# Twelve matmuls ahead of TensorE's program and one-element activations ahead of ScalarE's table switches, in a hybrid S5, pooling and SwiGLU block on eight cores

## The chip, the cores and the metric

One Trainium2 chip, all eight cores, each with 64 of the 512 positions. The metric is the device time of one execution on the slowest core, in microseconds (us), as a median over executions.

## The reference

One residual block on x of 512 x 2048, float32, and a final norm:

```
h = rms_norm(x); [u | v] = h @ w_in
y_ssm  = diagonal complex state-space scan of u, + D u, gelu -> g * sigmoid(g @ w_glu + b_glu)
y_pool = trailing-window means of v minus v, per-group matmul, scale
x = x + concat(y_ssm, y_pool) @ w_out
x = x + (silu(h2 @ w_gate) * (h2 @ w_up)) @ w_down      with h2 = rms_norm(x)
return rms_norm(x)
```

## The kernel before

Each core reads all weights, some 190 MB, as tiles of 128 x 2048 float32 (1 MB), through one queue that SyncE issues (`load(n)`, line 450). The list `STREAM` fixes their order. A tile goes into a slot of `raw` (4 slots early on, up to 20 once other buffers have been given up), and `load` waits until the slot's last user is done (line 394 for a tile that TensorE used, line 392 for one that ScalarE squared). `block.sync` starts with the constants `cs`, the 80 nearest rows of x (`near`), the first weight tile and the first two quarters of x (`xs`).

TensorE works in the order `PE_ORDER`, with small jobs set between the tiles by `place`. Its first job is `xp` (line 1302): sixteen float32 matmuls of 80 x 128 on 256 columns that pool x, for the v half of the input projection. The results go in pairs through four banks of PSUM. Pair 5 and the later ones wait until ScalarE has copied out the pair that is four earlier (`pe.wait_ge(xp_out, ...)`, copy on line 557). Then come the u tiles (lines 1408 to 1410): three matmuls in the fp32r format on 512 columns for each block and row tile, from a high and a low part of weights and of x. ScalarE makes the high parts (`hi`, line 498, and `x_hi`, line 505), VectorE the low ones (`lo`, line 841, and `x_lo`, line 847). v tiles (line 1279) stand between the u tiles. After them follow the state-space mixer (C on line 1355, Z on line 1346, B u on line 1331), the output projection and the GLU (line 1256), and eleven rounds of gate, up and down tiles (line 1256 too).

A line of `halves` or of the v job issues two matmuls of 64 columns of the array each, which run side by side. Each float32 matmul is two MATMUL records in the trace.

ScalarE's order is written out by hand. It starts with `near sq` (line 545, Square with a row sum), `near root` (line 549, Sqrt), `hi(0)`, `x_hi(0)`, `pms` (line 552, the scaled pooling matrix that `xp` needs), `x_hi(1)`, `hi(1)`, `trig` (lines 541 and 542, Sin), and then the eight copies of `xp`. A switch of function set is an ACT_TABLE_LOAD that the compiler puts directly in front of the first function that needs it, and in the trace it bears that function's line. VectorE prepares the mixer's parameters from `cs`, in the order `parameters_step`, `near_mean_square` (line 970), `parameters_until_phase`, `near_root` (lines 853 to 861), `lo(0)`, `x_lo(0)`, and so on.

Later on ScalarE has the GELUs (line 594), the copy of the GLU sums (line 607), their sigmoid (line 611), the squares and the root of the second norm (lines 616 and 620), the SiLUs (line 628) with a copy of the transposed product between two of them (line 635), and at the end the squares and the root of the last norm (lines 712 and 715).

Of the kernel before, what the change touches and what calls it, by code (L numbers as in the profile page):

```python
# [35 lines left out]
NW = 512  # L36
# [46 lines left out]
def slot4(k):  # L83

    return k // 4 * 4 + k % 2 * 2 + k % 4 // 2
# [29 lines left out]
def emit(nc, xT, x_near, x_rows, x_own, weights, small, blocks, c_raw_in, norm_final, out):  # L115
    f32, f32r, i32 = mybir.dt.float32, mybir.dt.float32r, mybir.dt.int32
    ALU, ACT, AX = mybir.AluOpType, mybir.ActivationFunctionType, mybir.AxisListType
# [6 lines left out]
    def at(name, shape, dt, offset):  # L124
        size = 4
        for n in shape[1:]:
            size *= n
        assert base + offset + size <= end, (name, offset, size)
        return nc.alloc_sbuf_tensor_at(name, shape, dt, offset=base + offset)
# [18 lines left out]
    def keep(name, shape, dt=f32):  # L148
        size = 4
        for n in shape:  # L150
            size *= n
        t = at(name, [P, *shape], dt, top[0])
        keep_at[name] = top[0]
        top[0] += (size + 31) // 32 * 32
        assert top[0] <= R_HI
        return t

    cs = keep("consts", [C_SMALL])
# [17 lines left out]
    lsprev = keep("lsprev", [2, RK])  # L176
    lstmp = keep("lstmp", [2, RK])
    y_sb = keep("y_sb", [2, OWN])
    gain, gffn = cs[:, C_GAIN:C_GAIN + KT], cs[:, C_GFFN:C_GFFN + KT]
    ident = cs[:, C_ID:C_ID + P]  # L180

# [50 lines left out]
    with ctx:  # L232
        ps = ctx.enter_context(nc.psum_tensor("ps", [P, 8, 512], f32))

        def sem(name):
            return ctx.enter_context(nc.semaphore(name))
# [4 lines left out]
        cs_full = sem("consts_full")  # L241
# [2 lines left out]
        xo_full = sem("x_own_full")  # L244
        gf_full = sem("final_gain_full")
        out_stored = sem("out_stored")
        h_hi = sem("x_hi_done")
        h_lo = sem("x_lo_done")
        hi_done = sem("w_hi_half_tile_done")
# [139 lines left out]
        def wait_tile(eng, n):  # L389

            if STREAM[n][0] == "rows":
                eng.wait_ge(rows_sq, ROW_ORDER.index(STREAM[n][1]) + 1)
            else:
                eng.wait_ge(w_used, USED_COUNT[n])
# [11 lines left out]
        def wait_chunk_used(eng, c):  # L406

            if c % 2:
                wait_tile(eng, U_TILES[c // 2])
            else:  # L410
                eng.wait_ge(half_used, c // 2 + 1)
# [76 lines left out]

        @block.scalar
        def _(act):  # L490
            def hi(c):

                n = U_TILES[c // 2]
                act.wait_ge(raw_full[RAW_SLOT[n]], 16 * RAW_USE[n])
                if c > 2:
                    wait_chunk_used(act, c - 3)
                cols = slice(2 * NW * (c % 2), 2 * NW * (c % 2) + 2 * NW)
                nc.scalar.copy(w_hi[c % 3][:, :], raw[RAW_SLOT[n]][:, cols]).then_inc(hi_done, 1)  # L498
# [137 lines left out]
                        .then_inc(F_rdy, 1)  # L636

            small_act("near sq", 0)
            small_act("near root", 0)  # L640
            hi(0)
# [51 lines left out]
            rho(3)  # L693
            small_act("gelu", 2)
            small_act("gelu", 3)
            small_act("gl", 0)
            small_act("sg", 0)
            small_act("gl", 1)
            small_act("sg", 1)
            small_act("rsq", 0)  # L700
            small_act("rsq", 1)
            small_act("root2", 0)
            for i in range(FB):
                small_act("silu", i)
                small_act("F", i)

            for b in range(2):
# [92 lines left out]

        @block.gpsimd
        def _(gp):
            gp.wait_ge(xp_done, 8)
            nc.gpsimd.memset(cf[:, :, :, :], 0.0).then_inc(cf_zero, 1)
            wait_tile(gp, V_DONE)
            gp.wait_ge(cf_rdy, 2)
            nc.gpsimd.memset(U[0:OWN, U_INDEX[3], :], 0.0).then_inc(u_cleared, 1)
            gp.wait_ge(gf_full, 32)
            gp.wait_ge(fin_rdy, 1)  # L810
            nc.gpsimd.tensor_tensor(gres[:, :], res_row[:, 0, :], gfin[:, 0, :], mult).then_inc(gres_rdy, 1)
# [437 lines left out]
        def _(pe):  # L1249
            mm = nc.tensor.matmul  # L1250
# [133 lines left out]
            def between(n, s):  # L1384
                for kind, r in after.get((n, s), ()):
                    small_pe(kind, r)

            for n in PE_ORDER:
                kind, a, b = STREAM[n]
                between(n, -1)  # L1390
                if kind != "u":
                    wait_weights(pe, n)
                if kind == "u":
                    for s in range(4):
                        kt, c = 4 * b + s, 2 * U_TILES.index(n) + s // 2
                        if s % 2 == 0:
                            pe.wait_ge(lo_done, c + 1)
                        if a == 0:
                            pe.wait_ge(h_lo, kt + 1)
                        w, wl = w_hi[c % 3][:, NW * (s % 2):NW * (s % 2) + NW], w_lo[RAW_SLOT[n]][:, NW * s:NW * s + NW]  # L1400
                        for blk in range(4):
                            if a == 1 and kt == 0:
                                pe.wait_ge(u_out[blk], 1)
                                if blk == 3:
                                    pe.wait_ge(own_out, 1)
                            ts_ = slice(P * blk, P * blk + P)
                            o = ps[:, blk, :]
                            mm(o, H_hi[:, kt, ts_], w, start=kt == 0, stop=False)  # L1408
                            mm(o, H_hi[:, kt, ts_], wl, start=False, stop=False)  # L1409
                            ins = mm(o, H_lo[:, kt, ts_], w, start=False, stop=kt == KT - 1)  # L1410
                            if s % 2 and blk == 3:
                                ins.then_inc(w_used if s == 3 else half_used, 1)
                            between(n, 4 * s + blk)
                    continue
                if kind == "out":
                    if a == 8:
                        wait_u_out(pe, 1)
                        pe.wait_ge(own_out, 2)
                    if a in (0, 4):
                        pe.wait_ge(m_rdy, a // 4 + 1)  # L1420
                    for b in range(2):
                        ins = halves(b, pmx[:, slot4(a - 8), :] if a >= 8 else u_ownT[:, a, :],
                                     raw[RAW_SLOT[n]][:, 2 * NW * b:2 * NW * b + 2 * NW], a == 8, a == 7)
                        if b:
                            ins.then_inc(w_used, 1)
                        elif a == 7:
                            ins.then_inc(out_done, 1)
                        if b == 0:
                            between(n, 1)
                elif kind == "glu":  # L1430
                    pe.wait_ge(g_rdy, 2 * b + 2)
                    if a == 0 and b == 0:
                        wait_u_out(pe, 1)
                        pe.wait_ge(own_out, 2)
                    for s in range(4):

                        ins = halves(2 + a, g_f[:, 4 * b + s, :], raw[RAW_SLOT[n]][:, NW * s:NW * s + NW],
                                     b == 0 and s == 0, b == 1 and s == 3)
                        if s < 3:
                            between(n, s)  # L1440
                elif kind in ("gate", "up"):
                    bank = (2 if kind == "gate" else 4) + a % 2
                    if b == 0 and a > 1:
                        pe.wait_ge(silu_done if kind == "gate" else ff_rdy, a - 1)
                    if kind == "gate" and a == 0 and b % 2 == 0:
                        wait_emptied(pe, ("jres", b // 2))
                    for s in range(4):
                        kt = 4 * b + s
                        ins = halves(bank, H2[:, slot8(kt), :], raw[RAW_SLOT[n]][:, NW * s:NW * s + NW],
                                     kt == 0, kt == KT - 1)  # L1450
                elif kind == "down":
                    if b == 0:
                        pe.wait_ge(F_rdy, a + 1)
                    for c in range(2):
                        ins = halves(c, F[a % 2][:, slot4(b), :], raw[RAW_SLOT[n]][:, 2 * NW * c:2 * NW * c + 2 * NW],
                                     a == 0 and b == 0, n == TILES - 1)
                        if n == TILES - 1:
                            ins.then_inc(down_done, 1)
                if kind != "out" and n < TILES - 1:
                    ins.then_inc(w_used, 1)  # L1460
                between(n, 3)
# [112 lines left out]
```

## Time and profile before

| | us |
|---|---|
| median of 3 runs | 647.45 (643.09 to 650.27) |
| the profiled execution's own time | 644.58 |
| span of its slowest core (core 2) | 643.0 |
| spans of all eight cores | 632.6 to 643.0 |

The rows below are of this one execution and of core 2 where nothing else is said. The span goes from a core's first to its last instruction; the execution's own time has 1.6 us more around it. PEclk is the mean granted TensorE clock of a stretch as a share of 2.4 GHz, so 0.50 is the level of 1.2 GHz. "idle before" in brackets is the engine's idle time directly ahead of an instruction, with what ended it.

### The profile page before, as it was taken

To read this page: it belongs to the slowest core of one execution; us is meant where nothing else is said; L and a number is where in the kernel's file an instruction comes from. 1 tells how busy PE (TensorE), PEld (TensorE's weight loads), DVE (VectorE), ACT (ScalarE), POOL (GpSimd) and SP (SyncE) were. 2 spreads that over 40 slices of the span, in tenths; PEclk is the share of its full clock that TensorE was granted. 3 is DMA by queue.
4 is the path that set the end of the run, shared out by engine and by line. 5 is a ranking of instruction groups with operands and counts; after the bars stand their busy time and mean duration, and the time that the engine had idled before them with its cause. 6 is when DMAs were issued, how large, how long until landed. Compare 5 with 4: busy or idle time off the path is not lost.

```text
span 643.0 us, 8233 instructions; the slowest of 8 cores (632.6 to 643.0 us)
## 1 busy us (share of the span) xinstructions
PE 495.5 (77%) x3154; PEld 298.0 (46%) x3154; DVE 192.0 (30%) x453; ACT 91.1 (14%) x149; POOL 3.8 (1%) x7
## 2 busy tenths in 40 slices
PE   0899997999989539999997777776666666767663
PEld 0666776788754423664543342433333232433421
DVE  3876886688888740200000000000000000000001
ACT  3742364111221001200000000000000000000002
POOL 0010000000000000000000000000000000000000
PEclk9999997997989859988888888888999999898997
DMA  8968965065699999999999999999999999999981
GB/s 244 339 247 289 336 202 173 2 208 184 209 308 314 330 345 320 328 341 341 347 346 339 326 343 341 348 345 323 342 342 344 345 342 328 344 341 341 346 288 47
DMA packets 26646, 190.80 MB, mean 297 GB/s; under 512 B 2976, under 2 KB 2976, under 8 KB 3744
## 3 DMA queue, kind: packets, MB, share of 16 engines
q1 hardware_dynamic: 26608, 190.28, 87.9%
q8 instruction: 26, 0.43, 0.3%
q14 instruction: 12, 0.10, 0.1%
HBM read 189.74 MB, written 0.52 MB: 296 GB/s over the span
## 4 chain that ended last, share of the span: by engine, by line
SPq 39%; PE 36%; DMA 13%; DVE 6%; issue 3%; ACT 2%; DVEq 0%; ACTq 0%
SPq L450 39%; PE ps L1256 14%; DMA raw<-weights 12%; PE ps L1408 4%; PE ps L1409 4%; PE ps L1410 4%; PE ps L1331 3%; PE ps L1302 2%; PE ps L1346 2%; PE ps L1279 2%; DMA near<-x_near 1%; PE ps L1310 1%; ACT U L535 1%; DVE lam L758 1%; DVE lam L733 1%
## 5 line engine op out<-in xcount | busy, mean ns | idle before, releaser
L1256 PE MATMUL ps<-raw,H 128*64 128x256 f32 x1408 | 185.7, 417 | 59.3 <-DMA raw<-weights 59.3
L1256 PEld LDWEIGHTS ps<-raw,H 128*64 128x64 f32 x1408 | 116.4, 148 | 132.2 <-issue 92.1
L1256 PE MATMUL ps<-raw,F 128*64 128x512 f32 x352 | 92.7, 652 | 32.4 <-DMA raw<-weights 32.2
L1156 DVE SCALAR_TENSOR_TENSOR fr<-ps,fin,sl 128x256 f32<-128x256 f32 x11 | 5.3, 484 | 343.4 <-PE ps L1256 343.4
L1256 PEld LDWEIGHTS ps<-raw,F 128*64 128x64 f32 x352 | 26.4, 144 | 85.6 <-issue 85.2
L1408 PE MATMUL ps<-w_hi,H_hi 128*128 128x512 f32 x128 | 53.7, 419 | 0.0
L1409 PE MATMUL ps<-w_lo,H_hi 128*128 128x512 f32 x128 | 51.4, 401 | 0.0
L1410 PE MATMUL ps<-w_hi,H_lo 128*128 128x512 f32 x128 | 51.0, 398 | 0.0
L635 ACT COPY F<-ps 128x256 f32<-128x256 f32 x11 | 4.1, 372 | 182.6 <-PE ps L1264 182.6
L1408 PEld LDWEIGHTS ps<-w_hi,H_hi 128*128 128x128 f32 x128 | 25.1, 196 | 7.8 <-issue 2.3
L1302 PE MATMUL ps<-pms,near 80*128 80x256 f32 x32 | 14.0, 638 | 18.4 <-ACT pms L552 18.4
L628 ACT ACTIVATE sl<-ps,fin 128x256 f32<-128x256 f32 x11 | 5.2, 473 | 157.6 <-PE ps L1256 157.5
L1410 PEld LDWEIGHTS ps<-w_hi,H_lo 128*128 128x128 f32 x128 | 24.9, 194 | 5.5
L1409 PEld LDWEIGHTS ps<-w_lo,H_hi 128*128 128x128 f32 x128 | 25.1, 196 | 4.8
L498 ACT CAST w_hi<-raw 128x1024 fp32r<-128x1024 f32 x16 | 16.4, 1045 | 43.2 <-PE ps L1410 27.1
L841 DVE TENSOR_TENSOR w_lo<-raw,w_hi 128x1024 fp32r<-128x1024 f32 x16 | 19.4, 1224 | 9.1 <-ACT w_hi L498 7.9
L1302 PEld LDWEIGHTS ps<-pms,near 80*128 80x128 f32 x32 | 10.6, 335 | 21.1 <-issue 18.4
L1331 PE MATMUL ps<-u_ownT,bb 32*128 32x64 f32 x128 | 18.9, 291 | 1.3
L1331 PEld LDWEIGHTS ps<-u_ownT,bb 32*128 32x128 f32 x128 | 16.9, 202 | 5.3 <-issue 5.3
L1256 PE MATMUL ps<-raw,pmx 128*64 128x512 f32 x64 | 17.0, 680 | 1.4 <-ACT U L535 1.4
L1279 PE MATMUL ps<-raw,XP 128*64 128x256 f32 x128 | 15.4, 384 | 1.5 <-DMA raw<-weights 1.5
L1256 PE MATMUL ps<-raw,u_ownT 128*64 128x512 f32 x64 | 14.2, 595 | 1.1 <-DVE u_ownT L1128 1.1
(164 smaller groups left out, 352.9 us busy)
## 6 DMA issues: line engine op xcount, KB each, us to landing
raw<-weights SPq DMA_DIRECT2D x169, 1024.0 KB, 33.0
xs<-xT SPq DMA_DIRECT2D x4, 1024.0 KB, 14.7
raw<-x_rows SPq DMA_DIRECT2D x4, 1024.0 KB, 10.2
bb<-blocks SPq DMA_DIRECT2D x1, 1536.0 KB, 13.8
near<-x_near SPq DMA_DIRECT2D x1, 640.0 KB, 7.1
c_in<-c_in SPq DMA_DIRECT2D x1, 512.0 KB, 11.4
res_row<-x_own SPq DMA_DIRECT2D x1, 512.0 KB, 12.9
gfin<-norm_final SPq DMA_DIRECT2D x2, 256.0 KB, 13.6
```

Of the source, the lines that this page charges most:

```text
L450: sp.dma_start(raw[slot][:, :], src).then_inc(raw_full[slot], 16)
L498: nc.scalar.copy(w_hi[c % 3][:, :], raw[RAW_SLOT[n]][:, cols]).then_inc(hi_done, 1)
L535: nc.scalar.activation(U[rows, U_INDEX[b], :], ps[rows, b, :], ACT.Copy, scale=rtok[rows, b:b + 1]) \
L841: nc.vector.tensor_tensor(w_lo[slot][:, cols], raw[slot][:, cols], w_hi[c % 3][:, :].bitcast(f32), sub) \
L1256: ins = mm(ps[OWN * h:OWN * h + OWN, bank, at_:at_ + n], stationary, moving[:, n * h:n * h + n], start=first, stop=last)
L1279: ins = mm(ps[OWN * h:OWN * h + OWN, 4, 256 * half:256 * half + 256], XP[:, kt, OWN * (2 * half + h):OWN * (2 * half + h) + OWN], raw[RAW_ ...
L1302: ins = mm(ps[:, 4 + k // 2 % 4, 256 * (k % 2):256 * (k % 2) + 256], near[:, P * k:P * k + P], pms[:, :], start=True, stop=True)
L1331: ins = mm(ps[:, 6 + c, OWN * k:OWN * k + OWN], bb[rows, o + P * n:o + P * n + P], u_ownT[rows, n, :], start=True, stop=True)
L1346: ins = mm(ps[64 * q:64 * q + 64, 4 + c, 64 * k:64 * k + 64], lamT[:, c, k, 64 * q:64 * q + 64], U[:, :, col:col + GCH], start=True, stop= ...
L1408: mm(o, H_hi[:, kt, ts_], w, start=kt == 0, stop=False)
L1409: mm(o, H_hi[:, kt, ts_], wl, start=False, stop=False)
L1410: ins = mm(o, H_lo[:, kt, ts_], w, start=False, stop=kt == KT - 1)
```

## The change

It adds a one-element buffer `scratch`, which GpSimd sets to 1.0 and announces, and a helper with which ScalarE applies a function to that element:

```diff
+    scratch = keep("scratch", [1])
+        scratch_rdy = sem("act_scratch_cleared")
 @block.scalar
+            def table_set(f):
+                nc.scalar.activation(scratch[:, :], scratch[:, :], f)
...
+            act.wait_ge(scratch_rdy, 1)
+            table_set(ACT.Sqrt)
             small_act("near sq", 0)
             small_act("near root", 0)
...
             small_act("gelu", 2)
             small_act("gelu", 3)
+            table_set(ACT.Sigmoid)
             small_act("gl", 0)
             small_act("sg", 0)
             small_act("gl", 1)
             small_act("sg", 1)
+            table_set(ACT.Sqrt)
             small_act("rsq", 0)
             small_act("rsq", 1)
             small_act("root2", 0)
+            table_set(ACT.Silu)
             for i in range(FB):
                 small_act("silu", i)
                 small_act("F", i)
+            table_set(ACT.Sqrt)
 @block.gpsimd
+            nc.gpsimd.memset(scratch[:, :], 1.0).then_inc(scratch_rdy, 1)
             gp.wait_ge(xp_done, 8)
 @block.tensor
+            pe.wait_ge(cs_full, 16)
+            for _ in range(12):
+                mm(ps[:, 7, :], ident, cs[:, 0:NW], start=True, stop=True)
             for n in PE_ORDER:
```

`ident` is the 128 x 128 identity inside `cs`, and `NW` is 512. The twelve float32 matmuls write bank 7 of PSUM, and nobody reads what they write. The loads of the Sin set (line 541), of the Sqrt set at `root` (line 567) and of the GELU set (line 594) are not touched.

## Rows read from the trace of the kernel before

**Rows 1.** The page: busy us by engine (share of the span); the last chain by engine

```profile
PE 495.5 (77%) x3154; PEld 298.0 (46%) x3154; DVE 192.0 (30%) x453; ACT 91.1 (14%) x149; POOL 3.8 (1%) x7
...
SPq 39%; PE 36%; DMA 13%; DVE 6%; issue 3%; ACT 2%; DVEq 0%; ACTq 0%
```

**Rows 2.** Windows by stage: length, busy of five engines, PEclk, DMA share, GB/s

```profile
40.00:54.00 14.00, 14.00 (x91) 9.35 (x91) 11.59 (x38) 3.05 (x3) 0.00 (x0) 1.00 0.65 237
...
218.00:234.00 16.00, 1.52 (x64) 1.27 (x63) 12.86 (x24) 0.31 (x1) 0.00 (x0) 0.67 1.00 345
...
260.00:308.00 48.00, 48.00 (x345) 27.32 (x347) 2.23 (x9) 4.46 (x7) 0.00 (x0) 0.85 1.00 344
```

**Rows 3.** The chain that ended last, first 33 us: start, us, what

```profile
1.52 7.07 DMA near<-x_near
...
8.66 1.28 ACT L545
9.96 2.01 ACT near_sqs L545 x2
...
17.74 0.52 ACT pms L552
18.25 0.14 issue
18.39 13.99 PE ps L1302 x32
32.38 0.43 PE ps L1408
```

**Rows 4.** Timeline of the first 46 us: start, us, engine, line, instruction

```profile
4.64 0.18 DVE L832 TENSOR_SCALAR par<-consts 128x32 f32<-128x32 f32 x1 [4.64 <-DMA consts<-small]
...
14.61 2.56 ACT L505 ACTIVATE H_hi<-xs,consts 128x512 fp32r<-128x512 f32 x4 [1.17 <-DMA xs<-xT]
...
18.75 2.56 ACT L505 ACTIVATE H_hi<-xs,consts 128x512 fp32r<-128x512 f32 x4 [0.50 <-DMA xs<-xT]
...
23.81 3.00 ACT L557 ACTIVATE XP<-ps,consts 128x256 f32<-128x256 f32 x8
...
34.74 0.63 PE L1408 MATMUL ps<-w_hi,H_hi 128*128 128x512 f32 x1
...
35.83 0.40 PE L1408 MATMUL ps<-w_hi,H_hi 128*128 128x512 f32 x1
```

**Rows 5.** Windows around later changes of the clock, same columns as rows 2

```profile
101.57:103.80 2.23, 0.00 (x0) 0.00 (x0) 1.81 (x5) 1.89 (x4) 0.00 (x0) 1.00 0.87 290
103.90:104.80 0.90, 0.01 (x2) 0.04 (x2) 0.90 (x1) 0.88 (x2) 0.00 (x0) 0.50 0.97 273
...
235.50:239.20 3.70, 3.68 (x16) 1.93 (x16) 0.00 (x0) 0.00 (x0) 0.00 (x0) 0.50 1.03 350
...
240.50:242.30 1.80, 1.80 (x16) 0.94 (x16) 0.42 (x1) 1.23 (x1) 0.00 (x0) 1.00 0.98 350
```

**Rows 6.** Timeline of core 7, TensorE, a wait for a weight tile

```profile
67.51 3.48 PE L1279 MATMUL ps<-raw,XP 128*64 128x256 f32 x16 [2.75 <-DMA raw<-weights]
```

**Rows 7.** Timeline of ScalarE and TensorE around the sigmoid

```profile
241.07 1.28 ACT L611 ACT_TABLE_LOAD   x1 [1.41 <-DVE du L1122]
...
243.46 1.94 PE L1256 MATMUL ps<-raw,u_ownT 128*64 128x512 f32 x8 [1.12 <-DVE u_ownT L1128]
```

**Rows 8.** The chain that ended last, from the last weight tile on

```profile
600.49 30.93 DMA raw<-weights
...
635.99 0.17 DVE fin L1239
...
636.23 1.28 ACT L715
637.52 0.21 ACT fin L715
...
639.22 0.75 DVE res_row L1244
```

## Prediction

> **What bounds the kernel now.** I read the page first. TensorE is busy for 77% of the span, and the chain that ended last belongs to SyncE's queue, TensorE and DMA for 88% [rows 1]. So I cut the span into stages with windows. From 218 us on the DMA share is 1.00 at 344 to 345 GB/s, also where TensorE is idle for nine tenths of the stretch (218 to 234) [rows 2]. There the weight stream sets the end, and a stall of ScalarE or TensorE costs nothing. Earlier it is otherwise: at 40 to 54 the DMA share is 0.65 and TensorE is busy all 14.00 us [rows 2], since the tiles wait for slots that TensorE has not freed. So time won or lost on TensorE in the first 178 us or so moves the whole weight stream. Third, the chain's first 33 us: the rows of x land (1.52 to 8.59), table load 1.28, Square 2.01, VectorE's work, `pms` 0.52, and then `xp`, 13.99 us of TensorE alone, until the first u matmul at 32.38 [rows 3]. Last, the chain's end: the last weight tile lands at 631.42, and a second table load of 1.28 stands between VectorE's mean and the root [rows 8].
>
> **The level of TensorE's clock.** `xp` has 32 records of 256 columns in 13.99 us, 437 ns each [rows 3]. The same kind of record in a later GLU group goes twice as fast once the level is up: 16 records, two side by side, take 3.68 us at 0.50 and 1.80 at 1.00 [rows 5]. So `xp` runs at 1.2 GHz throughout. The u matmuls after it take 0.63 us each until some 35.6 and 0.40 from 35.83 on [rows 4]. The column PEclk shows 1.00 for these first 35 us, which the pace contradicts; I go by the pace.
>
> **The twelve matmuls.** They can start when `cs` has landed, about 4.7 us, as VectorE does at 4.64 [rows 4]. One float32 matmul on 256 columns is two records of 437 ns at 1.2 GHz, so one on 512 columns costs 1.71 us there and 0.85 at 2.4 GHz. Twelve cost 20.5 us if the level stays down, 10.3 if it were up from the start. Nothing in this trace is a single float32 stream with all 128 rows, so the level is bounded from both sides. On the one side, `xp`, a single stream with 80 of 128 rows, never raised it in 13.99 us. On the other, float32 GLU matmuls with 128 rows, two of 64 columns side by side, began at 235.50 at 0.50 and had raised it by 240.50 [rows 5]. The twelve fill all 128 rows and all 128 columns as this pair does, and stand without a gap, so I take the GLU row. The rise took under 5.0 us there and 3.2 us under the u matmuls (32.38 to 35.6); an estimate of 4 us at 1.2 GHz from these costs 2 us more than the 10.3, and they end at 4.7 + 10.3 + 2 = 17.0 us.
>
> **The start of `xp`.** The first Sqrt load moves to about 1 us, behind GpSimd's memset, under the transfers, so Square starts 1.28 us earlier. VectorE's `near_root` then is ready 1.28 earlier too, but `pms` stands behind `x_hi(0)` in ScalarE's order. That is fed by a transfer and runs from 14.61 to 17.17 [rows 4]. `pms` starts at 17.2 in place of 17.74, `xp` at 17.8 in place of 18.39. The twelve (17.0) are done by then and hide there.
>
> **What is late next.** ScalarE reaches its first `xp` copy at 23.81, behind `x_hi(1)` (from 18.75, again fed by a transfer) [rows 4], `hi(1)` and the Sin load, none of which moves. With the clock up, TensorE has the four pairs that fit in PSUM at 17.8 + 3.4 = 21.2 and then waits for the copy of the first, 23.81 + 0.84 = 24.65: an idle time of 3.4 us that is new. In this trace the level fell after such gaps: core 2 was idle from 101.57, and from 103.90 on it stood at 0.50 [rows 5]; core 7 was idle for only 2.75 us, and the 16 records after it took 3.48 us, the slow pace [rows 6]. So I take it that the level is down again for the last four pairs and that `xp`, which never raised it, does not raise it now. They end at 24.65 + 4 x 1.71 = 31.5 in place of 32.38. That is 0.9 us won of what the twelve promise. The u matmuls then start at the low level as before, and I count the same slow stretch, 3.2 us.
>
> The Trainium skill, "TensorE: Matmul & The Clock Gate", in its section on HAM oscillation, has a rule against this change: an idle gap between bursts throttles the array again, and the next burst starts cold. By that rule the sum is -0.9 us at this place, without it -5.9 (the first rival); the gaps at 101.57 and on core 7 agree with it.
>
> **The other table loads.** Sigmoid: ScalarE waits between the last GELU and the GLU copy, so the load moves under that wait. Now it is 1.28 us at 241.07, and TensorE is idle 1.12 us before 243.46 [rows 7]. It would win up to 1.12, but the DMA share is 1.00 from 218 to 308 [rows 2], so I count 0. The loads for the second root and the first SiLU lie in that stretch too: 0. If the cover were gone, they would be worth at most 1.12 + 2 x 1.28 = 3.7. The last one counts: Sqrt is loaded while the down tiles run, and the chain at 636.23 loses 1.28 [rows 8]. Its gap from VectorE's mean (ends 636.16) to the root (637.52) is 1.36 [rows 8], so nothing more than the load is there. The one-element instructions cost 0.2 each, as the root of one column at 637.52 does, where ScalarE waits anyway. 
>
> **Sum.** -0.9 at the start and -1.28 at the end is -2.2 us on 644.58: 642.4. This execution lies 2.9 below the median of the runs, 647.45; carried over, the forecast is 645.3.
>
> **Rivals.**
> First, the clock holds. If the gap of 3.4 us is not enough to lose the level, the last four pairs go at ScalarE's pace, 24.65 + 4 x 0.85 = 28.1, 4.3 us earlier, and the u matmuls skip their slow 3.2 us, worth 1.6. VectorE, nearly without a pause there, could follow: 5.9 + 1.28 = 7.2, or 640.3. For it speaks only that the level is up when the gap begins. Against it stand both gaps above. Some of it may come in part, when the level falls only after the fifth or sixth pair.
> Second, the slower side: the twelve do not raise the level. They are one stream of float32 as `xp` is, and `xp` stayed slow for all its length. Then they end at 4.7 + 20.5 = 25.2, TensorE holds `xp` back from 18.39 to 25.2, and with 1.28 won at the end the kernel is 5.5 us slower: 653.0. It decides from the point where the twelve last beyond 17.8, at about 6 us of 1.2 GHz. For it speaks the nearest row by shape, against it the nearest by filled rows and columns.
> Third, the table part doesn't do what it says, as the compiler may place the loads otherwise or Square may call for another set. Then the 1.28 at the end stays, and only the clock part counts: 646.6.
>
> **How the numbers follow.** The forecast 0.60, the first rival 0.10, the second 0.25, the third 0.05. The range reaches from the first rival to the second, 640.3 to 653.5; the runs of one kernel spread over 7 us, which fills both ends. A measurement of this kernel can tell about 1% (6.5 us) from no change. Faster by more than that: about half of the first rival and a tenth of the forecast, 0.11. Slower by more: two fifths of the second rival and little else, 0.11. Within 1%: 0.78.
>
> **What would show it.** Right: the first of the twelve in pairs of slow records, the later ones at half their length, the end near 17; the first 16 of the 32 `xp` records at 2.4 GHz; an idle time of some 3 us before TensorE's ninth `xp` matmul, slow records after it, and the first u matmul at about 31.5; no table load on lines 545, 611, 620, 628 and 715, the last chain 1.28 shorter. Wrong: the twelve at 0.85 us a record to the end, `xp` starting after 20; or `xp` fast after the gap and u matmuls at 28; or TensorE's lead of 0.9 us at 32 gone by 178.

## The result and the profile after

Over 20 runs each, the changed kernel takes 641.59 us in the median and the kernel before 646.38. The ratio is 0.9946 with a 95% interval of 0.9927 to 0.9965, so by the ratio it is faster by 3.5 us (2.3 to 4.7). The chip has a slower state, in which two of the changed kernel's runs fell (649.25 and 663.68), and all ratios here leave such runs out. The forecast was 2.2 us; as a time it was 645.3, carried over from the 647.45 that three runs of the kernel before had given. The profiled execution's slowest core is core 3, with a span of 639.1 us; lines below line 495 are numbered higher than before (line 1315 is `xp`, 1424 to 1426 are the u matmuls, 1269 is the line of gate, up and down).

First the start on that core, from the timeline: start, us, engine, line, instruction.

```profile
1.24 1.28 ACT L495 ACT_TABLE_LOAD   x1 [1.24 <-POOL scratch L816]
...
4.00 11.93 PE L1403 MATMUL ps<-consts 128*128 128x512 f32 x24 [4.00 <-DMA consts<-small]
...
16.80 0.49 ACT L558 ACTIVATE pms<-consts,rtok 80x256 f32<-80x256 f32 x1
...
17.43 3.69 PE L1315 MATMUL ps<-pms,near 80*128 80x256 f32 x16 [1.50 <-ACT pms L558]
...
22.56 3.73 ACT L563 ACTIVATE XP<-ps,consts 128x256 f32<-128x256 f32 x10
...
23.53 6.82 PE L1315 MATMUL ps<-pms,near 80*128 80x256 f32 x16 [2.40 <-ACT XP L563]
...
29.79 0.99 PE L1424 MATMUL ps<-w_hi,H_hi 128*128 128x512 f32 x1
...
33.56 0.63 PE L1426 MATMUL ps<-w_hi,H_lo 128*128 128x512 f32 x1
...
34.29 0.40 PE L1425 MATMUL ps<-w_lo,H_hi 128*128 128x512 f32 x1
```

Against [rows 3, 4]: the table load sits at 1.24, long before the rows of x land. The twelve take 11.93 us in place of 20.5 at the slow level. The first 16 records of `xp` (its first eight matmuls) take 3.69 us. Then comes the idle time of 2.40, and the second 16 take 6.82, all but the first of them at the pace of before. The u matmuls start slow (0.63) and go fast (0.40) from 34.29, where on core 2 before they did from 35.6.

The windows of the same core, with PEclk as the third number from the end, say which level it is:

```profile
8.50:16.00 7.50, 7.43 (x18) 3.02 (x16) 3.66 (x21) 4.28 (x7) 0.00 (x0) 1.00 0.98 320
17.43:21.10 3.67, 3.67 (x16) 2.93 (x16) 3.67 (x7) 3.58 (x6) 0.00 (x0) 1.00 0.97 335
23.90:30.00 6.10, 6.10 (x17) 4.78 (x15) 4.41 (x31) 4.07 (x11) 0.00 (x0) 0.50 1.00 334
31.00:34.00 3.00, 3.00 (x9) 2.31 (x8) 1.06 (x5) 3.00 (x4) 1.28 (x1) 0.50 1.00 320
34.10:40.00 5.90, 5.90 (x36) 3.78 (x36) 4.61 (x18) 2.58 (x6) 0.00 (x0) 1.00 0.97 290
```

2.4 GHz under the twelve and the first half of `xp`, 1.2 GHz in the second half, and 2.4 GHz again only under the u matmuls. On this core the level fell at 23.9, just after the pause had ended at 23.53. Core 1 shows more plainly that the level can outlast the pause. Its pause of 2.08 us ends at 23.27, and these are windows of what follows:

```profile
23.30:25.00 1.70, 1.70 (x8) 1.52 (x9) 1.26 (x6) 1.70 (x6) 0.00 (x0) 1.00 1.02 337
25.20:28.00 2.80, 2.80 (x8) 2.17 (x7) 1.86 (x12) 2.42 (x7) 0.00 (x0) 0.50 0.93 304
```

The first eight records after the pause still go at 2.4 GHz, and the level falls at 25.1.

At the other end, the chain that ended last, against [rows 8]:

```profile
596.53 32.31 DMA raw<-weights
...
633.41 0.17 DVE fin L1252
...
633.66 0.21 ACT fin L727
...
635.36 0.75 DVE res_row L1257
```

The root follows the mean at once. From the last transfer's landing to the start of the last product it is 628.84 to 635.36, 6.5 us, and it was 631.42 to 639.22, 7.8 us.

One core of one execution is a thin base for 2 or 3 us, so from here on I read the starts of the same instructions on all eight cores and take their means (in us). The last column of times goes from the start of the last eight down records, which wait for the last weight tile, to the store. Each ratio is to the kernel before as measured beside that run, and rests on 5 to 12 runs but for the change's 20:

```
                     xp    9th xp  first u  first v  copy   last down to  ratio to before
                                   matmul   job      of U   the store     (95% interval)
before              18.17    -     31.60    36.03   101.72     8.43
the change          17.63  23.84   29.63    34.04    99.80     7.15     0.9946 (0.9927-0.9965)
twelve_only         18.08  23.90   29.42    33.91    99.37     8.43     0.9951 (0.9929-0.9974)
tables_only         18.00    -     31.44    36.04   101.87     7.15     0.9978 (0.9951-1.0006)
middle_loads_only   17.99    -     31.42    35.98   101.76     8.43     0.9990 (0.9963-1.0017)
last_load_only      17.99    -     31.42    35.80   101.36     7.15     0.9970 (0.9947-0.9994)
six                 17.64    -     31.07    35.59   101.15      -       0.9975 (0.9952-0.9999)
twelve_80rows       25.12    -     38.42    42.76   108.48      -       1.0086 (1.0054-1.0118)
twentyfour          27.56    -     34.28    37.30   103.34      -       0.9994 (0.9976-1.0012)
fill4               18.08  25.02   28.29    31.31    97.62      -       0.9919 (0.9890-0.9949)
trig_late           17.81  22.41   26.44    30.46    96.94      -       0.9899 (0.9870-0.9929)
trig_late_fill1     17.82  22.56   25.89    29.29    96.00      -       0.9897 (0.9867-0.9927)
trig_last_fill1     17.85  22.34   25.64    28.66    95.57      -       0.9898 (0.9862-0.9933)
```

A dash in the ninth matmul's column means that there was no pause in front of it; in the last column of times the runs below `last_load_only` are left out, as all of them have the early last load. With the change, the first u matmul is 1.97 us earlier, the first v job 1.99, the copy of U 1.92, and the way from the last down matmul to the store is 1.28 shorter. 1.9 and 1.28 make 3.2 of the 3.5 measured. The weight stream passes on what TensorE gains or loses in the first hundred microseconds: in the mean of the cores the 81st of its 169 transfers landed at 353.2 us before, at 350.9 with the change and at 360.7 in `twelve_80rows`; in the four other runs that win under 0.6 us at the first u matmul it was 353.6 to 354.5.

### The profile page after: what moved, and what is told of

It reads as the page before. It is cut to its first block, busy times and chain, and to the rows that moved or that the text cites. A ratio compares the mean times of both kernels' runs of the same rounds, so it can differ in the third digit from the quotient of the medians.

```text
span 639.1 us, 8289 instructions; the slowest of 8 cores (629.7 to 639.1 us)
## 1 busy us (share of the span) xinstructions
PE 481.6 (75%) x3178; PEld 292.2 (46%) x3178; DVE 192.1 (30%) x453; ACT 91.9 (14%) x154; POOL 3.9 (1%) x8
## 4 chain that ended last, share of the span: by engine, by line
PE 32%; DMA 30%; SPq 27%; DVE 5%; issue 3%; ACT 2%; DVEq 0%; ACTq 0%
DMA raw<-weights 28%; SPq L452 26%; PE ps L1269 11%; PE ps L1424 4%; PE ps L1425 4%; PE ps L1426 4%; PE ps L1344 3%; DMA xs<-xT 2%; PE ps L1292 2%; PE ps L1359 2%; PE ps L1315 1%; PE ps L1323 1%; ACT U L541 1%; DVE lam L770 1%; DVE lam L745 1%
## 5 line engine op out<-in xcount | busy, mean ns | idle before, releaser
L1269 PE MATMUL ps<-raw,H 128*64 128x256 f32 x1408 | 166.7, 382 | 72.6 <-DMA raw<-weights 72.6
L1269 PEld LDWEIGHTS ps<-raw,H 128*64 128x64 f32 x1408 | 108.2, 137 | 134.0 <-issue 104.0
L1269 PE MATMUL ps<-raw,F 128*64 128x512 f32 x352 | 84.7, 600 | 41.0 <-DMA raw<-weights 41.0
L1269 PEld LDWEIGHTS ps<-raw,F 128*64 128x64 f32 x352 | 25.1, 136 | 89.5 <-issue 89.2
L1292 PE MATMUL ps<-raw,XP 128*64 128x256 f32 x128 | 17.1, 416 | 3.1 <-DMA raw<-weights 3.1
L1269 PE MATMUL ps<-raw,pmx 128*64 128x512 f32 x64 | 17.8, 707 | 1.4 <-ACT U L541 1.4
L1403 PE MATMUL ps<-consts 128*128 128x512 f32 x24 | 11.9, 659 | 4.0 <-DMA consts<-small 4.0
L745 DVE TENSOR_TENSOR lam<-lam,powers 128x512 f32<-128x512 f32 (+5 forms) x32 | 13.7, 427 | 3.4
L770 DVE TENSOR_TENSOR lam<-lam,hT 128x512 f32<-128x512 f32 (+5 forms) x32 | 13.6, 426 | 3.3
```

The source lines that it names most:

```text
L745: step(eng.tensor_tensor(dst, lam[:, :, ks, src], one_bc(lp, i, 0, r, n)[:, :, ks, :], mult))
L770: last = eng.tensor_tensor(dst, dst, t, add)
L1269: ins = mm(ps[OWN * h:OWN * h + OWN, bank, at_:at_ + n], stationary, moving[:, n * h:n * h + n], start=first, stop=last)
L1292: ins = mm(ps[OWN * h:OWN * h + OWN, 4, 256 * half:256 * half + 256], XP[:, kt, OWN * (2 * half + h):OWN * (2 * half + h) + OWN], raw[RAW_ ...
```

## Experiments

Each kernel is the changed one with the edit shown; the expectations were written with 29.6, the change's mean first u matmul, in hand.

**The two parts apart.** `twelve_only` leaves out the setting of the scratch element and the five early loads, `tables_only` the twelve matmuls:

```diff
-            act.wait_ge(scratch_rdy, 1)
-            table_set(ACT.Sqrt)
...
-            nc.gpsimd.memset(scratch[:, :], 1.0).then_inc(scratch_rdy, 1)
```

> Only the twelve matmuls, no early table loads. If the two parts add, the first u matmul is as early as with the whole change (mean of the cores about 29.9 us, against 31.6 before; the gap ahead of the ninth xp matmul is the same and only pms is 0.6 later), the 1.28 us table load in front of the last root is back, and the kernel is about 2 us faster than before: ratio 0.997. Rival, the gain is all in the tables: ratio 1.000 and the first u matmul at 31 us or later.

Measured: ratio 0.9951, first u matmul at 29.42 in the mean. The twelve give all that is won at the start; the size was again larger than I expected (3.2 us for 2), though the interval reaches 0.9974.

```diff
-            pe.wait_ge(cs_full, 16)
-            for _ in range(12):
-                mm(ps[:, 7, :], ident, cs[:, 0:NW], start=True, stop=True)
```

> Only the early table loads, no matmuls in front. xp starts 0.6 us earlier and runs slow all through; first u matmul about 31.0 us. With 1.28 at the end this makes 1.9 us: ratio 0.997. Rival, the loads are worth nothing in front: first u matmul at 31.6 and 1.3 us, ratio 0.998. Rival, the middle loads count too (up to 3.7 us more): ratio 0.991 to 0.993.

Measured: 0.9978, first u matmul at 31.44 (31.0 expected, 31.6 before), the end shorter by 1.28. The interval holds 1.0006 too, so the time alone does not tell the first two readings apart. The third, a gain from the middle loads with 0.991 to 0.993, is outside it. No gain of the early first load shows by itself here: `xp` starts at 18.00 in place of 18.17, and at 17.4 to 18.8 by core, as the x transfers land, and the two runs below, which have no early first load, start it at 17.99 too.

**The loads in the middle.** Only the loads for the sigmoid, the second root and the SiLU are early (the wait for the scratch element stands at the first of them, and the twelve and the other two loads are out).

```diff
-            act.wait_ge(scratch_rdy, 1)
-            table_set(ACT.Sqrt)
             small_act("near sq", 0)
...
+            act.wait_ge(scratch_rdy, 1)
             table_set(ACT.Sigmoid)
...
                 small_act("F", i)
-            table_set(ACT.Sqrt)
```

> Only the loads for the first sigmoid, the second root and the first SiLU are early. My theory: the DMA engines are at 1.00 there, so TensorE resumes 1.1 us earlier after the sigmoid and the end does not move: ratio 1.000. Rival: what TensorE gains there reaches the end, 1.1 to 3.7 us, ratio 0.994 to 0.998.

Measured: 0.9990, and the interval reaches both 0.9963 and 1.0017, so the largest gain that the rival allowed (0.994) is out, and a gain of 1 to 2 us is not. The profile shows the local gain. Timeline of core 2, TensorE:

```profile
240.94 1.95 PE L1267 MATMUL ps<-raw,g_f 128*64 128x256 f32 x16
242.73 1.94 PE L1267 MATMUL ps<-raw,u_ownT 128*64 128x512 f32 x8
```

The pause of 1.12 us in [rows 7] is gone. The place is in the stretch in which the DMA share is 1.00 [rows 2]. In this run it is 0.99 to 1.01 on every core from 230 to 260 us. That the 1.12 us don't reach the end agrees with the time and with the DMA share, and is not more firmly shown than this.

**The last load.** Only the last `table_set(ACT.Sqrt)` stays; the twelve and the other loads are out.

```diff
...
                 small_act("F", i)
+            act.wait_ge(scratch_rdy, 1)
             table_set(ACT.Sqrt)
```

> Only the last root's load is early. The distance from the last down matmul to the store falls by 1.28 us (from 8.42 on core 0 of before to 7.15) and the time with it: ratio 0.998. Rival: the load was under the wait and something else holds the root; the distance falls by less than 0.3 us, ratio 1.000.

Measured: the distance is 7.15 on average in place of 8.43, on every core, and the ratio is 0.9970. The 1.28 us are on the path and fall to the kernel whole.

**What raises the level.** The twelve on 80 of the 128 rows, as `xp` has them:

```diff
-                mm(ps[:, 7, :], ident, cs[:, 0:NW], start=True, stop=True)
+                mm(ps[:, 7, :], ident[0:VT, :], cs[0:VT, 0:NW], start=True, stop=True)
```

> The twelve run on 80 of the 128 rows, as xp does. If rows are what told the GLU group from xp, the level does not rise under them: 24 slow records of 0.85 us end near 25 us, xp starts there and is slow, the first u matmul comes at 38 to 39 us, and with 1.28 us won at the end the ratio to before is 1.008. Rival: it was something else (a single stream raises the level whatever its rows, and xp had another reason): records at 0.43 us from about 8 us on, all as with the change, ratio 0.995.

Measured: 1.0086. Timeline of TensorE, core 1:

```profile
4.07 20.82 PE L1403 MATMUL ps<-consts 80*128 80x512 f32 x24 [4.07 <-DMA consts<-small]
24.68 13.86 PE L1315 MATMUL ps<-pms,near 80*128 80x256 f32 x32
37.98 0.99 PE L1424 MATMUL ps<-w_hi,H_hi 128*128 128x512 f32 x1
```

Same instruction, same count of columns, without a gap for 34 us on 80 rows, and the slow pace all through; on 128 rows the same matmuls were at the fast pace after a few microseconds. This is the second rival of the prediction made real, and with it the time that it was priced at: 5.5 us slower was forecast for it, and 0.0086 of 643 is 5.5. It was the row count that was changed, and only from 128 to 80; where between the two the behaviour changes was not tried.

**What keeps it.** Six matmuls in place of twelve:

```diff
-            for _ in range(12):
+            for _ in range(6):
```

> The whole change with six matmuls in place of twelve. They raise the level as before (by 7 to 11 us) but end near 11.5 us, and TensorE is idle for 6 us until pms. My theory, that an idle time loses the level: xp runs slow from its first record, first u matmul at 31.0 us (mean) as with the tables alone, ratio 0.998. Rival, what counts is that the level was up once, and xp keeps it: first u matmul at 29.6 as with twelve, ratio 0.995.

Measured: 0.9975, first u matmul at 31.07. Timeline of TensorE on core 2, and the window of its `xp`:

```profile
4.99 8.34 PE L1403 MATMUL ps<-consts 128*128 128x512 f32 x12 [4.99 <-DMA consts<-small]
17.55 13.97 PE L1315 MATMUL ps<-pms,near 80*128 80x256 f32 x32 [4.22 <-ACT pms L558]
```

```profile
17.50:31.00 13.50, 13.45 (x33) 10.29 (x33) 11.50 (x43) 10.55 (x22) 0.00 (x0) 0.51 1.00 336
```

The level was up for a while on all eight cores and was lost again between 13.9 and 17.8 us, on seven of them in the pause and on core 2 just after its end; `xp` gains nothing. So the twelve are worth their time only because they last until `xp` begins. Twenty-four of them last longer than that:

```diff
-            for _ in range(12):
+            for _ in range(24):
```

> Twenty-four matmuls in place of twelve. They end 10.2 us later, at about 27 us, xp starts there at the fast level and has no gap any more (ScalarE waits for TensorE): it takes about 7 us, the clock holds if xp can hold it, and the first u matmul starts at about 34 us, fast: TensorE is then about 2.5 us behind the change alone (0.995), ratio about 0.999. If xp can't hold the level even without a gap, its later records are slow, the first u matmul comes after 38 us, ratio 1.004 or more.

Measured: 0.9994, first u matmul at 34.28 in the mean, on all cores between 33.4 and 35.0. Timeline of TensorE on core 2, and the window of its `xp`:

```profile
4.42 22.40 PE L1403 MATMUL ps<-consts 128*128 128x512 f32 x48 [4.42 <-DMA consts<-small]
26.65 7.07 PE L1315 MATMUL ps<-pms,near 80*128 80x256 f32 x32
```

```profile
26.70:33.30 6.60, 6.60 (x32) 5.83 (x31) 4.49 (x33) 5.37 (x13) 0.00 (x0) 1.00 0.99 328
```

`xp` has no pause and takes 6.7 us at the fast level on every core. The 80-row matmuls, which did not raise the level, keep it here: in `six`, with idle time alone behind the last matmul on 128 rows, it was lost after 2.9 to 4.4 us. Whether they hold it for good or only put the fall off, this run does not tell, since with the change the level fell 5.5 to 8.6 us after the last of the twelve.

**The pause filled.** Four more matmuls of full rows between the eighth and the ninth matmul of `xp`:

```diff
+                        if k == 8:
+                            for _ in range(4):
+                                mm(ps[:, 0, :], ident, cs[:, 0:NW], start=True, stop=True)
                         if k > 7 and k % 2 == 0:
                             pe.wait_ge(xp_out, k // 2 - 3)
```

> The whole change, and four more such matmuls between the eighth and the ninth xp matmul, in the idle time, on PSUM bank 0. My theory: the level is lost by the idle time, so with it filled the granted clock stays at 1.00 through xp, the second half of xp takes 3.4 us in place of 5.4 to 7.2, and the first u matmul starts near 27.9 us in place of 29.6 (mean of the cores) and at the fast pace; the first v job comes about 3.3 us earlier than with the change alone, and the ratio to before falls to 0.989 or 0.990. Rival: xp with its 80 rows can't hold the level, the clock falls all the same, and the time is that of the change (0.995). Second rival: VectorE, nearly without a pause in this stretch, takes back the gain of TensorE by 100 us; then the first v job is early and the copy of U is not, ratio 0.993 to 0.995.

Measured: 0.9919. Timeline of TensorE on core 3, and two of its windows:

```profile
18.23 3.62 PE L1318 MATMUL ps<-pms,near 80*128 80x256 f32 x16
21.68 3.60 PE L1315 MATMUL ps<-consts 128*128 128x512 f32 x8
25.12 3.62 PE L1318 MATMUL ps<-pms,near 80*128 80x256 f32 x16
28.39 0.58 PE L1427 MATMUL ps<-w_hi,H_hi 128*128 128x512 f32 x1
28.81 0.40 PE L1428 MATMUL ps<-w_lo,H_hi 128*128 128x512 f32 x1
```

```profile
25.00:28.40 3.40, 3.40 (x18) 2.89 (x16) 2.31 (x15) 2.71 (x8) 0.00 (x0) 1.00 1.04 328
28.40:34.00 5.60, 5.60 (x33) 3.91 (x32) 4.80 (x25) 4.38 (x8) 1.84 (x1) 1.00 0.97 336
```

The level stays up on all cores until 60 us at least, the second half takes 3.6 us, and the u matmuls are fast from the first. The first v job comes 2.7 us before that of the change (3.3 expected: the filling ends 1.2 after the pause would have) and the copy of U 2.2. The ratio's interval overlaps that of the change, so it is these starts and not the time that show the gain. The four matmuls do two things at once, as they end the idle time and bring in full rows again; the next run shortens the pause without adding a matmul.

**The pause made short.** ScalarE's two sines and their load stand behind the fourth copy of `xp`:

```diff
-            small_act("trig", 0)
             for r in range(8):
+                if r == 4:
+                    small_act("trig", 0)
                 small_act("xp", r)
```

> The whole change, and ScalarE's two sines with their table load stand behind the fourth copy of xp in place of ahead of the first. The first copy is 1.5 us earlier, TensorE's gap falls from about 2.6 to about 1.1 us. My theory: the gap is then too short to lose the level, xp's second half is paced by ScalarE, with one pause of 1.5 us for the sines; the first u matmul starts near 26.5 to 28 us and fast, ratio 0.988 to 0.991. Rival: the pause only moves (the sines stand between the fourth and the fifth copy) and the level is lost later; first u matmul at 29 us, ratio 0.994. VectorE doesn't use the sines before 30 us, so it should not wait.

Measured: 0.9899, by the two ratios faster than the change by a further 0.5% or so, and the first u matmul at 26.44. The pauses are 0.5 to 1.4 us in place of 2.1 to 3.2, five cores keep the level, three lose it. The second pause of 1.5 us that I expected for the sines did not come, since the banks that pairs 5 to 8 need are freed by the first four copies.

The five cores that keep the level go 7.3 to 9.4 us from the last of the twelve to the first u matmul with nothing but 80-row matmuls and a short pause. So as far as these runs tell, it was the pause that took back the rest of the twelve's worth. The rival, that the level falls some time after the last full-row matmul whatever stands between, is left narrow room: two cores here kept it for over 9 us, and two cores of the change lost it after under 6, where `twentyfour` keeps it for 6.7 on all eight.

The same job on core 0, which keeps it, and on core 1, which doesn't:

```profile
21.81 3.69 PE L1316 MATMUL ps<-pms,near 80*128 80x256 f32 x16 [0.60 <-ACT XP L563]
```

```profile
22.80 6.51 PE L1316 MATMUL ps<-pms,near 80*128 80x256 f32 x16 [1.38 <-ACT XP L563]
```

And on core 6, which keeps it over nearly the same pause:

```profile
22.67 3.69 PE L1316 MATMUL ps<-pms,near 80*128 80x256 f32 x16 [1.33 <-ACT XP L563]
```

Adding one matmul in the pause should then help those three:

```diff
+                        if k == 8:
+                            for _ in range(1):
+                                mm(ps[:, 0, :], ident, cs[:, 0:NW], start=True, stop=True)
```

> As with the late sines, and one more matmul of full rows between the eighth and the ninth xp matmul. With the late sines three cores lost the level in a pause of 1.4 us. My theory: with the pause filled all eight keep it; first u matmul on every core between 25 and 27 us, first v job at 29.3 us in the mean (30.5 with the late sines alone, 34.0 with the change), ratio 0.987 to 0.989. Rival: VectorE and the weights limit from here on, the copy of U comes no earlier than with the late sines (96.9 us), ratio 0.990.

Measured: all eight cores keep the level, the first v job is at 29.29 as expected, but the ratio is 0.9897, that of the late sines alone. The copy of U comes at 96.0, where 96.9 was the mark of the rival. So part of the gain still arrives there and none can be told in the time. At this point the weight stream is at its limit in front as well. On core 0 the DMA share of 38 to 54 us is 0.99, where [rows 2] have 0.65 for 40 to 54; it is 0.99 to 1.01 on all eight cores, and on three of them TensorE already waits for some of this time:

```profile
38.00:54.00 16.00, 15.46 (x98) 10.40 (x97) 13.65 (x36) 2.00 (x2) 0.00 (x0) 1.00 0.99 340
```

With the sines behind the last copy, and the one matmul:

```diff
-            small_act("trig", 0)
             for r in range(8):
                 small_act("xp", r)
+            small_act("trig", 0)
```

> The sines stand behind the last copy of xp, and one more matmul fills the pause. No table load is left between the copies, so they end 1.5 us earlier; first v job at 28.9 us in the mean, and the sines are ready at about 30 us, when VectorE first wants them. If VectorE waits for them for under 1 us, the copy of U is as early as with the late sines and the fill, ratio 0.987 to 0.989. Rival: VectorE's chain is what counts from here, and its wait shows at the copy of U: 0.5 to 1 us later, ratio 0.989 to 0.990.

Measured: 0.9898, first v job at 28.66, copy of U at 95.57. No wait of VectorE for the later sines shows on any core, and again nothing of it can be told in the time. From the first v job to the copy of U it is 65.7 us before and 65.8 with the change, but 66.3, 66.5, 66.7 and 66.9 in `fill4` and the last three runs: the more is won in front, the more of it is lost again by 100 us. Any of the last three versions beats both kernels, by about 1.0% and 0.5%; the late sines alone are the smallest edit.

## Why the prediction was right, and where its sizes were off

**What bounds the kernel.** Right: starts won on TensorE at 30 us are there at 100 us (1.97 and 1.92), a loss too (`twelve_80rows`: 6.8 later at the first u matmul and at the copy of U), and the time follows. For the stretch from 218 us on see the middle loads below.

**The twelve raise the level.** Right. The row that I took, the GLU pair with all 128 rows, was the one that fits, and the rows are what counts, as the run on 80 rows shows. The level rose between 6.8 and 9.8 us by core, 3.9 us after the first of the twelve in the mean (4 forecast), and the twelve ended between 15.9 and 17.6 (17.0 forecast), under the wait for `pms`.

**The start of `xp`, 0.6 us earlier.** The profile of the change has 0.5 (17.63 against 18.17), but `tables_only` with the same early load has 18.00, no earlier than runs without it. So that the load made this difference is not shown.

**The level is lost by the pause.** Right in what it costs: the pause came on all eight cores, 2.5 us in the mean (3.4 forecast), the level fell on all of them between 22.4 and 25.5 us, and the u matmuls began at 1.2 GHz. Wrong in the moment: only on cores 0 and 5 was it down before the ninth matmul; on the other six it outlasted the pause and fell 0.4 to 1.8 us into the second half. The Trainium skill's rule in "TensorE: Matmul & The Clock Gate", section on HAM oscillation, lets the burst after a long enough idle gap start cold. Cores 0 and 5 agree with this, and seven cores of `six`; the other six cores here and core 0 of `twelve_only` started fast, and there the measurement decides. That the pause is the cause rests on `twentyfour` (no pause, level kept on eight cores), `trig_late` (shorter pause, kept on five) and `fill4`.

**The size at the start, -0.9 us.** This is the term that was mis-sized: the first u matmul is 1.97 us earlier in the mean. The two times of the forecast, 32.38 and 31.5, are ends of the last `xp` record, and a timeline has the first u matmul start some 0.6 earlier (31.82 on core 2 before); in the mean of the cores these ends are 32.16 before and 30.19 with the change. Two parts of the working made the gain small. "ScalarE reaches its first `xp` copy at 23.81" held for core 2 of that execution, the latest of the eight; the mean of the ninth matmul with the change is 23.84, not 24.65, which is 0.8 us. And "the level is down again for the last four pairs" is too hard on most cores: it fell up to 1.8 us after the ninth matmul had started (core 1: 23.27 and 25.1), and the second half took 5.4 to 7.2 us, 6.35 in the mean and not the 6.84 of the sum, which is 0.5 us. The text named this case under the first rival ("Some of it may come in part") and left it out of the sum.

**The end, -1.28 us.** Right, to the hundredth: 8.43 to 7.15. The figure of 2.66 us in "ScalarE: Activation LUTs" of the Trainium skill, section "What ACT_TABLE_LOAD costs", is not what this place gave back: 1.28.

**The middle loads, 0.** Not contradicted, and not shown either: 0.9990 with an interval that still has room for 2 us.

**The first rival, the clock holds.** In full it did not happen with the change on any core of the profiled execution, but it can: in the profile of `twelve_only`, core 0 had a pause of 2.30 us, kept the level through it, and was at the u matmuls at 27.19 (28.1 was forecast for this case):

```profile
23.85 3.69 PE L1308 MATMUL ps<-pms,near 80*128 80x256 f32 x16 [2.30 <-ACT XP L563]
```

**The third rival, the loads are placed otherwise.** It did not happen: the five early loads stand on line 495, with the one-element instructions, and none is left on the lines of the Square, the sigmoid, the second root, the SiLU and the last root.

## What to carry to other kernels

Matmuls that only warm TensorE paid here when they filled the array's 128 rows and lasted until the real work started, and they paid in full only where hardly a pause followed; count the pause after them before you count their gain. Look for what makes that pause, since moving two sines and their table load on ScalarE was worth about as much on top as the warm-up itself. A table load directly in front of an instruction on the last chain was worth its full length when a one-element instruction pulled it ahead, and nothing that could be measured where the weight stream is the limit.

## What was not expected of the hardware

The same 80-row float32 matmuls behave in two ways: at 1.2 GHz they did not raise the level in 34 us without a gap (`twelve_80rows`), at 2.4 GHz they kept it for the 6.7 us of `xp` on all eight cores (`twentyfour`), and on five cores of `trig_late` for up to 9.4 us with a short pause among them.

A pause's length alone did not decide. In `trig_late` a core lost the level after 1.11 us and another kept it over 1.33; in `twelve_only` one kept it over 2.30. What else decides was not tried.
